# Weighing 20 gathered V rows on TensorE with diagonal matrices while the dense gates are spread

## The chip, the cores and the metric

The kernel runs on one NeuronCore of a Trainium2 chip. The metric is the device time of one execution in microseconds (us), the median over several. Times of single steps come from one profiled execution.

## What is computed

One layer of a decoder trunk over 512 tokens of width 1024, all in float32. The part that matters here is the last one, a layer of product-key experts. Each token picks 16 of 16384 experts in each of 8 heads, and every expert is one row of U and one row of V:

```python
u = peer_u[ib]
a = jax.nn.gelu(jnp.einsum('thkd,td->thk', u, tb), approximate=False)
vv = peer_v[ib]
return jnp.einsum('thk,thkd->td', gb * a, vv)
```

So a token's output is the sum over 128 picked experts of (gate times gelu of the dot product with its U row) times its V row. A layer norm over `ALPHA * x1 + (1 + gate2) * y` ends the layer.

## The kernel before

The first 370 us or so are the mixers, the first layer norm and the scores of the experts' keys. They are not touched by the change.

After that the 512 tokens are handled in two ways at once. The tokens of blocks 2 and 3 (the dense half, `DT` = 256 tokens) are multiplied with **all** experts on TensorE; the gates of the experts that a token did not pick are zero. The tokens of blocks 0 and 1 (the gathered half) get only their picked rows, which indirect DMAs issued by GpSimd bring from memory. A "row" below is one such gather: one expert row for each of 128 tokens, a tile of 128 x 1024 floats (0.524 MB). There are 16 groups `n` of 16 rows (8 heads by two blocks; block = `n % 2`), so 256 U rows and 256 V rows, numbered `16 * n + s`.

The dense half runs through three stages:

1. **U pass** (L1534): 128 blocks of experts are streamed by SyncE through four buffers (`stream`), multiplied, and ScalarE writes their gelu to `dense`.
2. **Spread** (`dense_weights` on VectorE, L1113; L803 on ScalarE; L1551 on TensorE): the gates of the 256 tokens, 4 tokens at a time (64 steps `q`), are spread into a key-by-key matrix. VectorE makes two one-hot tiles (L1122 and L1125), ScalarE multiplies the first by the gates (L803, one instruction a token), TensorE multiplies the two tiles (L1551), and VectorE multiplies the result from PSUM into `dense` (L1132, two steps `q` later). The tiles are double-buffered by `q % 2`: VectorE makes the tiles of step `q` once TensorE has done those of step `q - 2`. The matrices go to four PSUM banks, those of tensors `pc` and `pd`.
3. **V pass** (L1560): 128 blocks of V are streamed the same way and multiplied with `dense` into PSUM `pa` and `pb`.

The gathered half runs beside these on VectorE: `dot` (L1070) multiplies a U row with the tokens and sums, `weigh` (L1094) adds a V row times its weight to `yf`. In the loop `group(n)`, the dot of row `r` is followed by the weighing of row `r - LAG`, `LAG` = 24. `weights(n)` (L1078, L1081) forms the 16 weights of a group when its first V row comes; ScalarE's part of it is `bundle(n)`: a gelu of the group's dots and an exp for the group after it. Between the rows stand the stages of choosing experts (`select_stage`), four for each group, in the first 8 rows of a group once the dense half has its gates.

VectorE's order is written out: groups 1 to 8 beside the U pass, then `dense_weights` alone, then groups 9 on beside the V pass. So rows 0 to 143 are dotted and 0 to 119 weighed before the spread.

GpSimd issues the gathers in one order: U row `r`, then V row `r - 24`. U rows have 4 buffers, so the gather of U row `r` waits for the dot of row `r - 4`; V rows have 3, so that of V row `v` waits until row `v - 3` is used (semaphore `s_vu`). From row 232 (`TAIL`) on, when no U row is left, V rows have 7 buffers. GpSimd works its queue in order: a gather that waits holds back all behind it.

SyncE streams the dense blocks, one when the block four before it is used. After V block 64 it also loads 3.7 MB for the end of the layer. The kernel ends with `normalise2` and `finish` for the four token blocks on VectorE: block 0 (`yf[:, 0]`) after row 239, block 1 after row 255, and blocks 2 and 3 from `pa` and `pb`.

Of the kernel before, what the change touches and what calls it, by code (L numbers as in the profile page):

```python
# [23 lines left out]
ALU = mybir.AluOpType  # L24
ACT = mybir.ActivationFunctionType

P = 128
# [4 lines left out]
TOPK = 16  # L32
# [8 lines left out]
def build(nc, x, c, w_mod, b_mod, w_in, conv_w, gla_gate_up, gla_gate_bias, gla_norm_g, w_out,  # L41
# [21 lines left out]
    with ctx:  # L63
# [6 lines left out]
        def sem(name):  # L70
            return ctx.enter_context(nc.semaphore(name))
# [111 lines left out]
        turned_ = late[:, 0:3 * DT].rearrange("p (c t) -> p c t", c=3)  # L183
        hot2 = [late[:, o:o + 4 * P].rearrange("p (s n) -> p s n", s=4) for o in (3 * DT, 3 * DT + 4 * P)]
# [103 lines left out]
        s_wm = sem("dense_weighted")  # L288
        s_fin = sem("result_ready")
# [42 lines left out]
        LAST_DENSE = 8  # L332

# [144 lines left out]
        def _(pool):  # L478
# [93 lines left out]
            for row in range(TOPK * NF + LAG):  # L572
                n, s = divmod(row, TOPK)
                for j in load_at.get(row, []):
                    load_scores(j)
                if n < NF:
                    gather_u(n, s)
                if row >= LAG:
                    gather_v(*divmod(row - LAG, TOPK))
                if n == 2 and s < 12:  # L580
                    x1(s // 3, s % 3)
# [3 lines left out]
        def _(act):  # L585
# [211 lines left out]
            act.drain()  # L797
            for t in range(DT):
                q, i = divmod(t, 4)
                if i == 0:  # L800
                    act.wait_ge(s_mo, q + 1)
                hot = hot1[q % 2][:, i, :]
                nc.scalar.activation(hot, hot, ACT.Identity, bias=0.0,  # L803
                                     scale=turned_[:, 2, t:t + 1]).then_inc(s_ga, 1)
            for n in range(LAST_DENSE, NF):
                bundle(n)
# [9 lines left out]
        def _(dve):  # L816
# [280 lines left out]
            def group(n, first=0, last=TOPK):  # L1097

                for s in range(first, last):
# [3 lines left out]
                    if row >= 0:  # L1103
                        if row % TOPK == 0:
                            weights(row // TOPK)
                        weigh(row // TOPK, row % TOPK)
# [6 lines left out]
            def dense_weights():  # L1113

                dve.drain()
                dve.wait_ge(s_tre, 2)
                four = (P, 4, P)
                for q in range(DT // 4 + 2):
                    if q < DT // 4:
                        if q >= 2:  # L1120
# [6 lines left out]
                                                ALU.is_equal).then_inc(s_ohv, 1)  # L1127
                    if q >= 2:
# [81 lines left out]
        def _(pe):  # L1210
# [329 lines left out]
            for tb in range(2):  # L1540
                for c_ in range(3):
                    mm = nc.tensor.transpose(bank[tb][:, P * c_:P * (c_ + 1)], picked[:, c_, tb, :], ident[:, :])
                mm.then_inc(s_tr, 1)
            for t in range(DT):
# [3 lines left out]
                if t % 4 == 0:  # L1548
# [3 lines left out]
                                 hot1[q % 2][:, t % 4, :], start=True, stop=True).then_inc(s_gt, 1)  # L1552

            pe.wait_ge(s_wm, DT // 4)
# [45 lines left out]
```

## Time and profile before

| | |
|---|---|
| median of 3 runs | 1562.23 us (1560.86 to 1565.31) |
| the profiled execution, its own time | 1564.67 us |
| its span in the trace | 1562.5 us |
| busy share of the span: TensorE, VectorE, GpSimd, ScalarE | 88%, 76%, 43%, 17% |
| memory traffic | 474.07 MB, mean 303 GB/s |
| U pass of the dense half (end) | 894.9 us |
| spread | 912.8 to 1029.3 us |
| V pass on TensorE | 1029.5 to 1485.4 us |
| last V row weighed | 1533.4 us |

Positions are microseconds from the start of the span. Shares over the whole span mix stages with different limits; the table is only a map of the stages.

### The profile page before, as it was taken

What the parts mean: (1) busy time and instruction counts of PE and PEld (TensorE: products, weight loads), DVE (VectorE), ACT (ScalarE), POOL (GpSimd) and SP (SyncE); (2) the same over time, 40 slices, a digit from 0 to 9 for tenths busy, and PEclk for the clock granted to TensorE, in tenths of its full rate; (3) what the DMA queues carried; (4) which work ended last, traced back from release to release, by engine and by line L of the source; (5) the groups of instructions that cost most, each with busy time, mean ns of one, the idle gap of its engine ahead of it and who ended that gap; (6) DMA issues with size and microseconds to landing.
All of it is one profiled execution on the core that took longest, in us unless ns stands there. A gap on an engine that the chain in (4) does not pass through costs nothing.

```text
span 1562.5 us, 15816 instructions
## 1 busy us (share of the span) xinstructions
PE 1373.0 (88%) x5099; PEld 902.7 (58%) x5099; DVE 1191.9 (76%) x2284; ACT 266.1 (17%) x616; POOL 678.8 (43%) x578
## 2 busy tenths in 40 slices
PE   2999999989999999999999846689999969999900
PEld 2474677555478888888888735544444424444400
DVE  4640364767999999999999799996867767676688
ACT  1413001012112121212121247730000000000001
POOL 1003300235865454545555530035666655656670
PEclk9899999999999999999999979999999989999955
DMA  9954111459989999999999950059999999999982
GB/s 342 407 194 162 55 41 46 157 201 358 321 306 409 369 389 366 380 368 387 396 408 392 409 205 1 1 200 409 409 409 407 409 396 411 403 408 403 400 289 113
DMA packets 138919, 474.07 MB, mean 303 GB/s; under 512 B 15019, under 2 KB 30933, under 8 KB 134741
## 3 DMA queue, kind: packets, MB, share of 16 engines
q0 software_dynamic: 75648, 274.24, 45.9%
q1 hardware_dynamic: 59334, 194.65, 32.3%
q10 hardware_dynamic: 3856, 4.19, 0.7%
q8 instruction: 40, 0.66, 0.2%
q14 instruction: 41, 0.34, 0.1%
HBM read 464.64 MB, written 8.39 MB: 303 GB/s over the span
## 4 chain that ended last, share of the span: by engine, by line
DVE 39%; DMA 26%; PE 18%; issue 7%; DVEq 6%; POOL 3%; ACT 0%; POOLq 0%; ACTq 0%
DMA rings<-in_peer_v,idx 22%; DVE yf L1094 12%; PE pa L1269 7%; DVE rings L1070 5%; DVEq L1025 3%; POOL rings L500 3%; PE pb L1393 3%; DVE temps L1122 2%; DVE hT L1125 2%; DVE big L1132 2%; DMA rings<-in_peer_u,idx 2%; PE pb L1269 2%; DVE temps L997 1%; DVE temps L994 1%; DVE temps L1035 1%
## 5 line engine op out<-in xcount | busy, mean ns | idle before, releaser
L500 POOL DMA_INDIRECT rings<-in_peer_v,idx x256 | 298.9, 1168 | 479.4 <-DVE yf L1094 436.9
L500 POOL DMA_INDIRECT rings<-in_peer_u,idx x256 | 309.0, 1207 | 231.3 <-DVE idx L1005 100.0
L1094 DVE SCALAR_TENSOR_TENSOR yf<-rings,temps,yf 128x1024 f32<-128x1024 f32 x254 | 325.9, 1283 | 80.0 <-DMA rings<-in_peer_v,idx 75.8
L1070 DVE CUSTOM_DVE_ANT_0 rings<-rings,h2f 128x1024 f32<-128x1024 f32 x256 | 322.1, 1261 | 82.8 <-DMA rings<-in_peer_u,idx 82.4
L1560 PE MATMUL pa<-rings,big 128*128 128x512 f32 x256 | 121.9, 599 | 15.3 <-DMA rings<-in_peer_v 14.5
L1560 PE MATMUL pb<-rings,big 128*128 128x512 f32 x256 | 120.3, 592 | 0.0
L1560 PE MATMUL pa<-hT,big 128*128 128x512 f32 x256 | 120.3, 592 | 0.0
L1560 PE MATMUL pb<-hT,big 128*128 128x512 f32 x256 | 120.3, 592 | 0.0
L1269 PE MATMUL pa<-hT,big 128*128 128x256 f32 (+2 forms) x368 | 118.1, 478 | 0.0
L1534 PE MATMUL pc<-hT,rings 128*128 128x256 f32 x512 | 113.1, 379 | 0.0
L1534 PE MATMUL pb<-hT 128*128 128x256 f32 x512 | 113.1, 379 | 0.0
L1534 PE MATMUL pd<-hT 128*128 128x256 f32 x512 | 113.1, 379 | 0.0
L1534 PE MATMUL pa<-hT,rings 128*128 128x256 f32 x512 | 113.1, 379 | 0.0
L1534 PEld LDWEIGHTS pd<-hT 128*128 128x128 f32 x512 | 97.3, 190 | 13.2
L1534 PEld LDWEIGHTS pa<-hT,rings 128*128 128x128 f32 x512 | 97.3, 190 | 13.2
L1534 PEld LDWEIGHTS pb<-hT 128*128 128x128 f32 x512 | 97.3, 190 | 13.2
L1534 PEld LDWEIGHTS pc<-hT,rings 128*128 128x128 f32 x512 | 97.2, 190 | 13.2
L1269 PEld LDWEIGHTS pa<-hT,big 128*128 128x128 f32 (+1 forms) x368 | 69.1, 190 | 44.3 <-issue 37.1
L1560 PEld LDWEIGHTS pa<-rings,big 128*128 128x128 f32 x256 | 49.0, 192 | 77.1 <-issue 60.8
L803 ACT ACTIVATE temps<-temps,hT 128x128 f32<-128x128 f32 x256 | 81.7, 390 | 51.0 <-DVE temps L1122 51.0
L823 DVE SCALAR_TENSOR_TENSOR big<-big,siluc 128x2048 f32<-128x2048 f32 x24 | 56.4, 2351 | 38.4 <-DMA big<-in_w_mod 21.3
L1560 PEld LDWEIGHTS pb<-rings,big 128*128 128x128 f32 x256 | 48.7, 190 | 61.5 <-issue 61.5
(225 smaller groups left out, 1561.2 us busy)
## 6 DMA issues: line engine op xcount, KB each, us to landing
rings<-in_peer_ut SPq DMA_DIRECT2D x64, 512.0 KB, 6.8
hT<-in_peer_ut SPq DMA_DIRECT2D x64, 512.0 KB, 6.8
rings<-in_peer_v SPq DMA_DIRECT2D x64, 512.0 KB, 6.8
hT<-in_peer_v SPq DMA_DIRECT2D x64, 512.0 KB, 6.7
big<-in_w_mod SPq DMA_DIRECT2D x24, 1024.0 KB, 9.7
big<-in_w_in SPq DMA_DIRECT2D x12, 1024.0 KB, 5.7
big<-in_wq_tiles SPq DMA_DIRECT2D x8, 1024.0 KB, 8.4
big<-in_w_out SPq DMA_DIRECT2D x1, 4096.0 KB, 16.4
```

The lines of the kernel that those rows point to most:

```text
L500: pool.indirect_dma_start(ring, None, table[:, :], bass.IndirectOffsetOnAxis(ap=idx_col, axis=0)).then_inc(landed, 16)
L803: nc.scalar.activation(hot, hot, ACT.Identity, bias=0.0, scale=turned_[:, 2, t:t + 1]).then_inc(s_ga, 1)
L823: nc.vector.scalar_tensor_tensor(out=acc, in0=m_ring[:, i % 4, :], scalar=siluc[:, k:k + 1], in1=acc, op0=ALU.mult, op1=ALU.add).then_inc( ...
L1025: dve.drain()
L1070: nc.vector.tensor_tensor_reduce(out=u, in0=u, in1=h2f[:, n % 2, :], scale=1.0, scalar=0.0, op0=ALU.mult, op1=ALU.add, accum_out=dots[:, n ...
L1094: nc.vector.scalar_tensor_tensor(out=y, in0=v, scalar=coef, in1=y, op0=ALU.mult, op1=ALU.add).then_inc(s_vu, 1)
L1122: nc.vector.tensor_tensor(hot1[q % 2], iota[:, :].unsqueeze(1).to_broadcast(four), turned_[:, 0, 4 * q:4 * q + 4].unsqueeze(2).to_broadcas ...
L1125: nc.vector.tensor_tensor(hot2[q % 2], iota[:, :].unsqueeze(1).to_broadcast(four), turned_[:, 1, 4 * q:4 * q + 4].unsqueeze(2).to_broadcas ...
L1269: mm = nc.tensor.matmul(into, w[:, k, lo:lo + m], rhs, start=k == 0, stop=k == KC - 1)
L1393: mm = nc.tensor.matmul(mix_ps(b)[:, 512 * half:512 * (half + 1)], mixT[:, k, b * P:(b + 1) * P], wout[:, k, 512 * half:512 * (half + 1)], ...
L1534: mm = nc.tensor.matmul(u_bank(i)[:, 0:DT], experts[:, k, :], hT[:, 1, k, :], start=k == 0, stop=k == KC - 1)
L1560: mm = nc.tensor.matmul((pa, pb)[tb][:, 512 * half:512 * (half + 1)], dense[:, i, tb * P:(tb + 1) * P], stream[m % RS][:, 512 * half:512 * ...
```

## The change

Twenty V rows, 120 to 139 (the last 8 of group 7, of block 1, and the first 12 of group 8, of block 0), are no longer weighed by VectorE in the V pass. They are gathered during the spread and weighed by TensorE: ScalarE multiplies the identity by a column of weights (`diag`, double-buffered), and two matmuls of 512 columns with that diagonal matrix as the weights add the row to PSUM `pb` (rows 120 to 127) or `pa` (128 to 139), which are free in the spread. VectorE adds the two sums to `yf` with one `tensor_tensor` each, at steps 32 and 64. `weights(8)` moves from the V pass to step 4 of the spread, and `bundle(8)` on ScalarE from behind the spread to ahead of it. GpSimd's order is changed to match.

```diff
+        diag = [late[:, o:o + P] for o in (3 * DT + 8 * P, 3 * DT + 9 * P)]
...
+        SPREAD_AT = TOPK * (LAST_DENSE + 1)
+        BY_TENSOR = range(SPREAD_AT - LAG, SPREAD_AT - LAG + 20)
+        row_half_at = {2 + 3 * k + half: (row, half) for k, row in enumerate(BY_TENSOR) for half in range(2)}
+        last_of_group = TOPK * LAST_DENSE - 1
...
-                if row >= LAG:
+                if row == SPREAD_AT + RU - 1:
+                    for v_row in range(row - LAG, BY_TENSOR[-1] + 1):
+                        gather_v(*divmod(v_row, TOPK))
+                elif row >= LAG and not SPREAD_AT + RU <= row <= BY_TENSOR[-1] + LAG:
                     gather_v(*divmod(row - LAG, TOPK))
...
             act.drain()
+            bundle(LAST_DENSE)
             for t in range(DT):
...
+                if i == 3 and row_half_at.get(q + 1, (0, 1))[1] == 0:
+                    row = row_half_at[q + 1][0]
+                    if row > last_of_group:
+                        act.wait_ge(s_w8, 1)
+                    if row >= BY_TENSOR[0] + 2:
+                        act.wait_ge(s_vu, row - 1)
+                    n, s = divmod(row, TOPK)
+                    nc.scalar.activation(diag[row % 2], ident[:, :], ACT.Identity, bias=0.0,
+                                         scale=expof[:, n % 4, s:s + 1]).then_inc(s_dg, 1)
...
-                    if row >= 0:
+                    if row >= 0 and row not in BY_TENSOR:
...
+                def add_rows(b, rows_done):
+                    dve.wait_ge(s_vu, rows_done)
+                    nc.vector.tensor_tensor(yf[:, b, :], yf[:, b, :], (pa, pb)[b][:, :], ALU.add).then_inc(s_ya, 1)
...
+                    if q == 4:
+                        weights(LAST_DENSE)
+                        nc.vector.nop(nofuse=True).then_inc(s_w8, 1)
+                    if q == 32:
+                        add_rows((LAST_DENSE - 1) % 2, last_of_group + 1)
+                    if q == DT // 4:
+                        add_rows(LAST_DENSE % 2, BY_TENSOR[-1] + 1)
...
+            def weigh_row(row, half):
...
+                if half == 0:
+                    pe.wait_ge(s_dg, row - BY_TENSOR[0] + 1)
+                    pe.wait_ge(landed, 16 * times)
...
+                mm = nc.tensor.matmul((pa, pb)[n % 2][:, cols], diag[row % 2], v[:, cols],
+                                      start=row in (BY_TENSOR[0], last_of_group + 1),
+                                      stop=row in (last_of_group, BY_TENSOR[-1]))
+                if half == 1:
+                    mm.then_inc(s_vu, 1)
...
+                if t % 4 == 3 and q in row_half_at:
+                    weigh_row(*row_half_at[q])
+
+            pe.wait_ge(s_ya, 2)
             pe.wait_ge(s_wm, DT // 4)
```

Line numbers of the changed kernel differ from those of the kernel before: L1093, L1149, L1152 and L1166 on VectorE are the old L1070, L1122, L1125 and L1132; L1602 and L1614 on TensorE the old L1551 and L1560; L510 and L551 on GpSimd the old L500 and L541.

**GpSimd, at the start of the spread.** Before, around U row 147 (`rings<-in_peer_u,idx` is the gather of a U row, `rings<-in_peer_v,idx` that of a V row, `temps<-scores_d` a load of key scores):

```order
L500 DMA rings<-in_peer_u,idx 128x1024
L500 DMA rings<-in_peer_v,idx 128x1024
L500 DMA rings<-in_peer_u,idx 128x1024
L500 DMA rings<-in_peer_v,idx 128x1024
L541 DMA temps<-scores_d 128x256
L500 DMA rings<-in_peer_u,idx 128x1024
```

and now, from U row 147 on:

```order
L510 DMA rings<-in_peer_u,idx 128x1024
L510 DMA rings<-in_peer_v,idx 128x1024 x17
L510 DMA rings<-in_peer_u,idx 128x1024 x3
L551 DMA temps<-scores_d 128x256
L510 DMA rings<-in_peer_u,idx 128x1024 x14
L510 DMA rings<-in_peer_v,idx 128x1024
L510 DMA rings<-in_peer_u,idx 128x1024
```

The gathers of V rows 123 to 139 now stand in one run behind U row 147 and ahead of U row 148; then come 17 U rows (148 to 164) with no V row between them, and from V row 140 on the two alternate as before.

**TensorE, in the spread.** Before, the transposes of the gates are followed by the matmuls of the 64 steps, 4 each, with nothing between (`pc` and `pd` are the PSUM banks, in turn for two steps each):

```order
L1542 MATMUL pa<-ident,temps 128x128 x6
L1551 MATMUL pc<-temps,hT 128x128 x8
L1551 MATMUL pd<-temps,hT 128x128 x8
L1551 MATMUL pc<-temps,hT 128x128 x8
```

and now, in the same place (`pb<-rings,hT` is half a V row with a diagonal matrix):

```order
L1576 MATMUL pa<-ident,temps 128x128 x6
L1602 MATMUL pc<-temps,hT 128x128 x8
L1602 MATMUL pd<-temps,hT 128x128 x4
L1589 MATMUL pb<-rings,hT 128x512
L1602 MATMUL pd<-temps,hT 128x128 x4
L1589 MATMUL pb<-rings,hT 128x512
L1602 MATMUL pc<-temps,hT 128x128 x8
L1589 MATMUL pb<-rings,hT 128x512
```

A half row follows the gate matmuls of two steps out of every three, from step 2 to step 60.

**VectorE, at the end of the spread.** Before, the last product is followed by group 9, where each dot (two `ISA` rows of L1070) has a weighing (L1094) behind it, and the first stage of a choice (L1032 to L1036) follows the first pair:

```order
L1125 TENSOR_TENSOR hT<-iota,hT 128x512
L1132 TENSOR_TENSOR big<-big,pc 128x128x4
L1132 TENSOR_TENSOR big<-big,pd 128x128x4 x2
L1070 ISA rings,temps<-rings,h2f 128x1024
L1070 ISA temps 128x1
L1094 SCALAR_TENSOR_TENSOR yf<-rings,temps,yf 128x1024
L1032 MAX temps<-temps 128x8 x2
```

and now:

```order
L1152 TENSOR_TENSOR hT<-iota,hT 128x512
L1166 TENSOR_TENSOR big<-big,pc 128x128x4
L1142 TENSOR_TENSOR yf<-yf,pa 128x1024
L1166 TENSOR_TENSOR big<-big,pd 128x128x4 x2
L1093 ISA rings,temps<-rings,h2f 128x1024
L1093 ISA temps 128x1
L1055 MAX temps<-temps 128x8 x2
```

The second sum of TensorE's rows (L1142) stands ahead of the last two products, on which the V pass waits, and the weighings of the next 20 rows are gone.

## Rows read from the trace of the kernel before

**Rows 1.** the page: the chain that ended last, by line

```profile
DMA rings<-in_peer_v,idx 22%; DVE yf L1094 12%; PE pa L1269 7%; DVE rings L1070 5%; DVEq L1025 3%; POOL rings L500 3%; PE pb L1393 3%; DVE temps L1122 2%; DVE hT L1125 2%; DVE big L1132 2%; DMA rings<-in_peer_u,idx 2%; PE pb L1269 2%; DVE temps L997 1%; DVE temps L994 1%; DVE temps L1035 1%
```

**Rows 2.** windows: busy us of each engine, granted clock, DMA share, GB/s

```profile
core 0: us, PE busy (x) PEld busy (x) DVE busy (x) ACT busy (x) POOL busy (x), PEclk, DMA share, GB/s
...
912.80:1029.30 116.50, 75.38 (x512) 65.30 (x512) 115.44 (x192) 82.84 (x258) 2.72 (x3) 0.97 0.07 24
...
1050.00:1250.00 200.00, 200.00 (x467) 88.54 (x466) 145.71 (x253) 9.55 (x15) 122.40 (x99) 1.00 1.03 409
...
1480.00:1530.00 50.00, 5.44 (x13) 2.09 (x11) 41.79 (x44) 2.94 (x4) 32.74 (x27) 0.59 0.87 301
```

**Rows 3.** timeline of the end: start, length, engine, line

```profile
1485.30 1.10 POOL L500 DMA_INDIRECT rings<-in_peer_v,idx  x1 [2.57 <-DVE yf L1094]
...
1509.15 0.94 POOL L500 DMA_INDIRECT rings<-in_peer_v,idx  x1 [0.31 <-issue]
...
1511.34 22.11 DVE L1094 SCALAR_TENSOR_TENSOR yf<-rings,temps,yf 128x1024 f32<-128x1024 f32 x16
...
1524.85 1.08 POOL L500 DMA_INDIRECT rings<-in_peer_v,idx  x1 [0.30 <-issue]
```

**Rows 4.** GpSimd's gathers in the V pass: ns, first and last start

```profile
L500 POOL DMA_INDIRECT rings<-in_peer_u,idx x108: 933/976/1997, 1033.8 to 1481.7; - x108
L500 POOL DMA_INDIRECT rings<-in_peer_v,idx x107: 932/1175/1924, 1036.7 to 1480.0; - x107
...
DMA to landing us min/median/max: 5.3/10.2/16.9
```

**Rows 5.** timeline of one step of the spread

```profile
939.68 0.68 DVE L1122 TENSOR_TENSOR temps<-iota,hT 128x512 f32<-128x512 f32 x1
940.28 0.68 DVE L1125 TENSOR_TENSOR hT<-iota,hT 128x512 f32<-128x512 f32 x1
940.39 1.28 ACT L803 ACTIVATE temps<-temps,hT 128x128 f32<-128x128 f32 x4 [0.52 <-DVE temps L1122]
940.88 0.68 DVE L1132 TENSOR_TENSOR big<-big,pc 128x512 f32<-128x512 f32 x1
...
941.07 1.15 PE L1551 MATMUL pd<-temps,hT 128*128 128x128 f32 x8 [0.65 <-DVE hT L1125]
941.48 0.68 DVE L1122 TENSOR_TENSOR temps<-iota,hT 128x512 f32<-128x512 f32 x1
```

**Rows 6.** timeline of TensorE in the V pass

```profile
1036.46 1.88 PE L1560 MATMUL pa<-hT,big 128*128 128x512 f32 x4
1038.18 1.88 PE L1560 MATMUL pb<-hT,big 128*128 128x512 f32 x4
```

**Rows 7.** timeline of ScalarE behind the spread: a table load

```profile
1028.29 1.28 ACT L702 ACT_TABLE_LOAD   x1
```

**Rows 8.** one line of VectorE: the weights of a group

```profile
L1081 DVE SCALAR_TENSOR_TENSOR temps<-temps x16: 233/234/235, 368.1 to 1511.0; 128x16 f32<-128x16 f32 x16
```

**Rows 9.** one line of VectorE: a product with one side in PSUM

```profile
L1139 DVE TENSOR_TENSOR big<-pa,big x1: 1224/1224/1224, 1541.5 to 1541.5; 128x1024 f32<-128x1024 f32 x1
```

**Rows 10.** timeline of gathers beside the first tiles of the spread

```profile
913.81 1.08 POOL L500 DMA_INDIRECT rings<-in_peer_v,idx  x1 [0.31 <-issue]
913.99 0.68 DVE L1122 TENSOR_TENSOR temps<-iota,hT 128x512 f32<-128x512 f32 x1
```

**Rows 11.** the last gathers, from issue to landing

```profile
DMA to landing us min/median/max: 4.8/5.8/6.5
```

**Rows 12.** SyncE's loads of the V pass

```profile
L463 SPq DMA_DIRECT2D hT<-in_peer_v x62: 327/328/328, 1040.1 to 1471.7; - x62
...
DMA to landing us min/median/max: 5.0/6.8/24.7
```

**Rows 13.** windows around the start of the spread

```profile
917.00:919.00 2.00, 2.00 (x12) 2.00 (x11) 2.00 (x4) 1.48 (x5) 0.00 (x0) 0.56 0.92 320
919.00:921.00 2.00, 1.50 (x11) 1.12 (x9) 2.00 (x4) 1.48 (x6) 0.00 (x0) 1.00 0.60 242
```

More of the change, by code:

```diff
@@ L288, in build @@
         s_wm = sem("dense_weighted")
+        s_w8 = sem("weights_for_tensor_ready")
+        s_dg = sem("diagonal_of_weights_ready")
+        s_ya = sem("rows_of_tensor_added")
         s_fin = sem("result_ready")
@@ L804, in _ @@
                                      scale=turned_[:, 2, t:t + 1]).then_inc(s_ga, 1)
-            for n in range(LAST_DENSE, NF):
+                if i == 3 and row_half_at.get(q + 1, (0, 1))[1] == 0:
[7 more added lines that the diff above has]
+                                         scale=expof[:, n % 4, s:s + 1]).then_inc(s_dg, 1)
+            for n in range(LAST_DENSE + 1, NF):
                 bundle(n)
@@ L1543, in _ @@
                 mm.then_inc(s_tr, 1)
+            def weigh_row(row, half):
+                n = row // TOPK
+                cols = slice(512 * half, 512 * (half + 1))
+                v, landed, times = v_slot(row)
+                if half == 0:
+                    pe.wait_ge(s_dg, row - BY_TENSOR[0] + 1)
+                    pe.wait_ge(landed, 16 * times)
+                    if row == BY_TENSOR[0]:
+                        pe.wait_ge(s_tre, 2)
+                mm = nc.tensor.matmul((pa, pb)[n % 2][:, cols], diag[row % 2], v[:, cols],
[3 more added lines that the diff above has]
+                    mm.then_inc(s_vu, 1)
             for t in range(DT):
```

## Prediction

> **What bounds the kernel now.** I began with the page's chain of work that ended last: its largest part is the landing of gathered V rows (22%), and the weighing of these rows on VectorE (L1094) is another 12% [rows 1]. So the gathered half ends the kernel. Then the windows by stage [rows 2]. In the spread VectorE is busy for 115.4 of 116.5 us and memory moves 24 GB/s: a stage bound by VectorE, with an idle memory. In the V pass it is the other way round: 409 GB/s, the highest rate that any long window shows, and a DMA share of 1.03, while VectorE has 54 of 200 us to spare. TensorE is busy for all of that window too, so two things could end the stage: its own work, which is done 5.4 us into the last window, at 1485.4 [rows 2], and the gathers. The gathers are later: at 1485.3 the first of the last 25 V rows is issued, at 1524.9 the last, and the last weighing ends at 1533.4 [rows 3]. What follows (29.1 us of layer norms to 1562.5) the change does not touch.
>
> The pace of a gather in the V pass: GpSimd issues U rows from 1033.8 to 1481.7, and between these two 107 U rows and 107 V rows follow [rows 4]; 447.9 / 214 = 2.09 us a row. After the stream falls silent memory drops to 301 GB/s [rows 2] and gathers are issued every 1.59 us (16 of them from 1485.30 to 1509.15 [rows 3]): there GpSimd and VectorE set the pace.
>
> **The spread, part by part.** One step takes 1.80 us (939.68 to 941.48), three VectorE instructions 0.60 us apart without a gap [rows 5].
>
> TensorE. A 128x512 matmul is two records; four records start within 1.72 us [rows 6], so half a row costs 0.86 us. The gates of a step take 1.15 us [rows 5]. Over three steps, with two half rows: 3 x 1.15 + 2 x 0.86 = 5.17 us, under 5.40. The order inside matters too. Gates of the step shown end at 942.22, and VectorE needs them for the first tile two steps on, at 943.28: a slack of 1.06 us. The first half row ends at 943.08 instead of idle, so the next gates start 0.21 us late; the second half row makes the gates after it 0.42 us late; the step without a half row makes it good. The slack never goes below 0.6 us. I cost TensorE's 40 matmuls at nothing; if that cover is gone, every us is VectorE's wait, and 40 x 0.86 = 34 us would be the whole price.
>
> ScalarE. Four gate products take 1.28 us, then 0.52 us idle [rows 5]. A diagonal is an instruction of the same shape, about 0.32 to 0.39 us, once in three steps: nothing. Its wait for `s_vu` is for a row that TensorE finished several steps before. `bundle(8)` goes ahead of the loop: gelu, table load and exp after the last dot. It is about 2 us, most of it the table load of 1.28 us [rows 7], and ScalarE has nothing to do there until VectorE's first tile, some 2 us after that dot: nothing, and 2 us if it is not covered.
>
> VectorE is the bound, so its additions count in full: `weights(8)`, two small instructions (one is 0.23 us [rows 8]) with drains, 0.6 us; two sums of 128x1024 with one side in PSUM, 1.22 us each by the nearest row [rows 9]. Sum 3.1 us (between 2.6 and 4). Behind the second sum stand the last two products, for which the V pass on TensorE waits: it too starts 3.1 us late.
>
> GpSimd. V rows 123 to 139 are now issued in the spread, each when the row three before it is used, every 5.4 us. Issuing costs 1.08 us, beside a tile of 0.68 us on VectorE that is no longer than the others [rows 10, 5]; landing takes 5.8 us when the stream is silent [rows 11]; row `r + 3` is due some eight steps, 14.4 us, after row `r` is used. Hidden, with 7 us to spare. U row 148, behind them in the queue, waits for a dot that comes after the spread anyway.
>
> A rule speaks against this. The Trainium skill, in "SBUF — State Buffer", section "Who interferes with whom", says that a VectorE instruction with two inputs in SBUF contends with a GpSimd instruction that reads SBUF, and that the one that comes second is blocked for the whole instruction. Both tile instructions have two such inputs. The row of VectorE beside a gather shows no lengthening, so by the row the price is nothing; by the rule it would be a gather's 1.08 us on VectorE 17 times, 18 us.
>
> **The V pass.** Ahead of the last U gather, 16 V rows are gone from GpSimd's queue (124 to 139), and row 123, which stood 1.24 us ahead of U row 148: 16 x 2.09 + 1.2 = 34.7 us. This holds because the stream's share is set by TensorE's pace, not by the gathers: a row less gives back 2.09 us as long as the stream runs.
>
> Against that: for 17 U rows on end only the 4 U buffers hold gathers; the 3 V buffers stand empty. At best that costs nothing. At worst each of the four takes a loaded landing (10.2 us median [rows 4]), a dot (1.3 us, taken like the weighing beside it) and 0.3 us until the issue: 11.8 / 4 = 2.95 us a row, 0.86 more than now, for 16 rows 14 us. But a landing of 10.2 us belongs to more rows in flight; with the unloaded 5.8 us it is (5.8 + 1.6) / 4 = 1.85, below 2.09. Also, the choosing stages stand in the first 8 rows of group 9 and now have only dots between them. I take 4 us, nearer to nothing.
>
> So the last U row is issued at 1481.7 + 3.1 - 34.7 + 4 = 1454.1. Then 25 V rows follow. The stream still runs: its last load is issued at 1471.7 and lands 6.8 us later [rows 12], now 3.1 us later, at 1481.6. Until then (1481.6 - 1454.1) / 2.09 = 13.2 rows; the other 11.8 at 1.59 us take 18.8: last issue at 1500.4. Landing 5.8, weighing 1.3: 1507.5 in place of 1533.4. Gain 25.9 us.
>
> A second way to the same: 20 rows are 10.5 MB, 25.6 us at 409 GB/s. The stretch without the stream shrinks from about 47 us to 19 us, and it ran at 301 instead of 409: 28 x 0.26 = 7.4 us more. Less 3.1 and 4: 25.9.
>
> The profiled execution took 1564.67 us with this span, so its like would take 1538.8; it lies 2.4 us above the median. Against the median of 1562.23 the forecast is **1536.3, say 1536 us**.
>
> **The rivals.**
>
> 1. *Only the bytes count*: the end of the gathers moves by 25.6 us of transfer, the start by 3.1, and nothing is won in the tail. 22.5 us, 1540. For it: the V-only tail now shares the memory with the stream for over half its length. Against: the working above, but it rests on averages.
> 2. *The spread grows by more than its sum.* Where a record costs its 0.59 us and not 0.43, three steps take 3 x 1.15 + 4 x 0.59 = 5.81 us of TensorE, 0.41 more than VectorE's 5.40; 20 times is 8 us: 1544. Gathers that block VectorE for 18 us: 1554. Against: the paces in [rows 6, 10].
> 3. *No gain, since TensorE's V pass ends the kernel*: it ends at 1488.5, and the work behind it, which starts with the product at 1541.5 now [rows 9], takes 21.0 us: the end can't be before 1509.5. For no gain the V pass would have to be 53 us longer. The rows would have to be done before it; by the sum they end 19 us after it. Only a U-only stretch without any loss, and faster gathers, could come near, and that would still be faster, not the same. This can only bound the gain.
> 4. *Slower: TensorE's clock falls in the spread.* It starts at half clock: the granted clock is 0.56 from 917 to 919 and 1.00 from 919 to 921 [rows 13], after the 18 us between the U pass and the spread without a matmul; 0.50 is 1.2 GHz, 1.00 is 2.4. If the waits of `weigh_row` for a diagonal or a row left it at the lower level, three steps would take twice 5.17, 10.3 us in place of 5.4: 4.9 us for each row, 98 us for all 20: 1634. From 6 rows at half clock on (29 us) the change is slower. Against it: the spread ran at a mean of 0.97 with TensorE busy for 75 of 116.5 us [rows 2], and the change makes it busier.
>
> **How the numbers follow.** My sum 0.62; only bytes 0.15; spread longer by 8 to 18 us 0.13; slower by the clock or a like stall 0.04; a gain above 33 us, with no loss in the U-only stretch (4 us less) and a quicker tail (up to 4 us), 0.06. The unknown U-only term alone reaches from 1532 (nothing) to 1546 (14 us). The range 1529 to 1545 leaves out the longest spreads, the slow case and some of the large gains: 2 in 10. A difference of 0.3% (5 us) is about what the measurement can tell from none. Faster 0.94, same 0.02, slower 0.04: of the spread's cases even the 18 us one leaves 8 us.
>
> **What would show it.** The steps of the spread stay at 1.80 us and the spread ends near 1032.4; first TensorE block of the V pass near 1032.6. Memory shows about 90 GB/s in the spread. The V rows of the spread land well before their matmuls: no wait of TensorE for `rings`. U gathers 148 to 164 are issued every 2.1 to 2.5 us. The last V row is weighed near 1507, and TensorE's V pass ends near 1488. I am wrong if steps with half rows are longer than 1.80 us, if U rows alone come slower than 2.5 us, or if the tail of 25 V rows takes more than 50 us.

## The result and the profile after

The changed kernel takes 1539.66 us (median of 4 runs, 1537.7 to 1546.65), the kernel before 1561.55 us on the same chip (4 runs, 1556.74 to 1565.31): a ratio of 0.9869, with the interval 0.9847 to 0.9891. That is 20.5 us faster (17 to 24 by the interval, on 1562). The profiled execution of the changed kernel took 1538.74 us with a span of 1536.7.

The page's chain of work that ended last, by line:

```profile
DMA rings<-in_peer_v,idx 20%; DVE yf L1117 12%; PE pa L1303 7%; DVE rings L1093 6%; DMA rings<-in_peer_u,idx 4%; DVEq L1048 3%; PE pb L1427 3%; DVE temps L1149 2%; DVE hT L1152 2%; DVE big L1166 2%; PE pb L1303 2%; POOL rings L510 2%; DVE temps L1017 1%; DVE temps L1020 1%; PE pb L1291 1%
```

It reads like the one before [rows 1]: gathered V rows and their weighing still end the kernel, with 20% in place of 22%. U rows have doubled, from 2% to 4%.

Windows by stage, with the columns of [rows 2]:

```profile
core 0: us, PE busy (x) PEld busy (x) DVE busy (x) ACT busy (x) POOL busy (x), PEclk, DMA share, GB/s
912.80:1029.30 116.50, 99.34 (x586) 71.93 (x585) 115.83 (x193) 86.48 (x270) 25.63 (x18) 0.99 0.30 90
...
1048.00:1248.00 200.00, 200.00 (x468) 88.73 (x467) 143.34 (x257) 9.55 (x15) 117.81 (x99) 1.00 1.02 403
...
1300.00:1480.00 180.00, 180.00 (x421) 79.78 (x420) 120.08 (x169) 7.86 (x12) 109.75 (x89) 1.00 1.02 406
1480.00:1500.00 20.00, 4.00 (x10) 1.50 (x8) 17.62 (x21) 1.44 (x2) 11.40 (x11) 0.69 0.77 277
```

In the spread memory now moves 90 GB/s and no longer 24 [rows 2], TensorE is busy for 99.3 us and no longer 75.4, and VectorE is as full as before. The granted clock there is 0.99, the upper level of 2.4 GHz. In the V pass memory is about as full as before: 403 and 406 GB/s, against 409 [rows 2].

The spread in detail, around one step, with start, length, engine and line:

```profile
926.58 0.68 DVE L1149 TENSOR_TENSOR temps<-iota,hT 128x512 f32<-128x512 f32 x1
...
927.15 1.02 PE L1589 MATMUL pb<-rings,hT 128*128 128x512 f32 x2
...
928.01 1.10 PE L1602 MATMUL pc<-temps,hT 128*128 128x128 f32 x8
928.38 0.68 DVE L1149 TENSOR_TENSOR temps<-iota,hT 128x512 f32<-128x512 f32 x1
928.95 1.02 PE L1589 MATMUL pb<-rings,hT 128*128 128x512 f32 x2
...
930.18 0.68 DVE L1149 TENSOR_TENSOR temps<-iota,hT 128x512 f32<-128x512 f32 x1
...
930.75 1.52 POOL L510 DMA_INDIRECT rings<-in_peer_v,idx  x1 [3.88 <-PE pb L1589]
930.78 0.68 DVE L1152 TENSOR_TENSOR hT<-iota,hT 128x512 f32<-128x512 f32 x1
```

The first tiles of the steps start at 926.58, 928.38 and 930.18: 1.80 us apart, as in [rows 5], with half a row (two records of L1589) between the gates. GpSimd waits for TensorE to give a buffer free (3.88 us), as the prediction said. VectorE waited for TensorE hardly at all in the whole spread; its waits there are:

```profile
DVE temps L1149 <- PE pc L1602: 1.0, 1, 1.0
DVE big L1166 <- PE pc L1602: 0.2, 1, 0.2
```

And GpSimd's gathers of the spread landed in 4.7 to 6.3 us:

```profile
L510 POOL DMA_INDIRECT rings<-in_peer_v,idx x17: 932/1532/1537, 919.1 to 1007.6; - x17
...
DMA to landing us min/median/max: 4.7/4.9/6.3
```

The end of the kernel, which decided the size of the gain. The timeline of GpSimd and VectorE; what stands in brackets is the idle time ahead of an instruction and what ended it:

```profile
1450.44 1.67 POOL L510 DMA_INDIRECT rings<-in_peer_u,idx  x1 [0.30 <-issue]
...
1476.52 1.28 DVE L1117 SCALAR_TENSOR_TENSOR yf<-rings,temps,yf 128x1024 f32<-128x1024 f32 x1 [1.11 <-DMA rings<-in_peer_v,idx]
...
1477.96 1.28 DVE L1117 SCALAR_TENSOR_TENSOR yf<-rings,temps,yf 128x1024 f32<-128x1024 f32 x1 [0.15 <-DMA rings<-in_peer_v,idx]
...
1479.33 1.22 DVE L1173 TENSOR_TENSOR big<-yf,big 128x1024 f32<-128x1024 f32 x1
...
1485.17 6.84 DVE L1117 SCALAR_TENSOR_TENSOR yf<-rings,temps,yf 128x1024 f32<-128x1024 f32 x5
1487.22 1.43 POOL L510 DMA_INDIRECT rings<-in_peer_v,idx  x1 [5.86 <-DVE yf L1117]
...
1492.48 15.17 DVE L1117 SCALAR_TENSOR_TENSOR yf<-rings,temps,yf 128x1024 f32<-128x1024 f32 x11 [0.47 <-DVE yf L1117]
```

Up to 1479.33 VectorE waits for rows to land (1.11 and 0.15 us ahead of the last two weighings of block 0). From there on it is the other way round: VectorE does the layer norm of block 0 (L1173 and on) and then weighs 16 rows with a single pause of 0.47 us, and GpSimd stands for 5.86 us until VectorE gives a buffer free.

Five marks in the traces cut the span into stages. The third column is a later profile of the same changed kernel (its runs are told below); lengths in us:

| | before | changed | changed, again |
|---|---|---|---|
| spread starts (first tile) at | 912.8 | 909.7 | 913.4 |
| from there to the first U gather behind the spread | 121.0 | 121.4 | 121.5 |
| to the last U gather | 447.9 | 419.3 | 420.1 |
| to the layer norm of block 0 (row 239 is weighed) | 23.8 | 28.9 | 29.8 |
| to the end | 57.0 | 57.4 | 57.4 |

Two things stand in this table. The gain is made between the first and the last U gather, 28.6 and 27.8 us, and part of it is given back behind the last, 5.1 and 6.0 us. And the first row is no part of the change: up to the spread the programs do the same work, and in the traces of this study the spread starts anywhere from 907.7 to 913.4. The profile right after the change happened to start it 3.1 us early, so its span is 25.8 us shorter, but 22.7 from the start of the spread; the second profile gives 20.9 there, and the medians 20.5 and 22.2.

### The profile page after: what moved, and what is told of

It reads as the page before. It is cut to its first block, busy times and chain, and to the rows that moved or that the text cites. A ratio compares the mean times of both kernels' runs of the same rounds, so it can differ in the third digit from the quotient of the medians.

```text
span 1536.7 us, 15991 instructions
## 1 busy us (share of the span) xinstructions
PE 1398.2 (91%) x5179; PEld 912.2 (59%) x5179; DVE 1169.8 (76%) x2266; ACT 271.8 (18%) x636; POOL 675.7 (44%) x578
## 4 chain that ended last, share of the span: by engine, by line
DVE 40%; DMA 26%; PE 18%; issue 7%; DVEq 6%; POOL 3%; ACT 0%; POOLq 0%; ACTq 0%
DMA rings<-in_peer_v,idx 20%; DVE yf L1117 12%; PE pa L1303 7%; DVE rings L1093 6%; DMA rings<-in_peer_u,idx 4%; DVEq L1048 3%; PE pb L1427 3%; DVE temps L1149 2%; DVE hT L1152 2%; DVE big L1166 2%; PE pb L1303 2%; POOL rings L510 2%; DVE temps L1017 1%; DVE temps L1020 1%; PE pb L1291 1%
## 5 line engine op out<-in xcount | busy, mean ns | idle before, releaser
L510 POOL DMA_INDIRECT rings<-in_peer_v,idx x256 | 299.2, 1169 | 420.8 <-DVE yf L1117 305.4
L510 POOL DMA_INDIRECT rings<-in_peer_u,idx x256 | 305.8, 1194 | 268.1 <-DVE idx L1028 99.9
L1093 DVE CUSTOM_DVE_ANT_0 rings<-rings,h2f 128x1024 f32<-128x1024 f32 x256 | 320.7, 1256 | 86.0 <-DMA rings<-in_peer_u,idx 85.2
L1117 DVE SCALAR_TENSOR_TENSOR yf<-rings,temps,yf 128x1024 f32<-128x1024 f32 x234 | 303.1, 1295 | 74.5 <-DMA rings<-in_peer_v,idx 70.3
L1614 PE MATMUL pa<-rings,big 128*128 128x512 f32 x256 | 122.3, 600 | 14.7 <-DMA rings<-in_peer_v 13.0
L1614 PE MATMUL pb<-rings,big 128*128 128x512 f32 x256 | 120.3, 593 | 0.0
L1614 PE MATMUL pa<-hT,big 128*128 128x512 f32 x256 | 120.3, 592 | 0.0
L1614 PE MATMUL pb<-hT,big 128*128 128x512 f32 x256 | 120.3, 593 | 0.0
L1614 PEld LDWEIGHTS pa<-rings,big 128*128 128x128 f32 x256 | 49.1, 192 | 76.5 <-issue 62.7
L1614 PEld LDWEIGHTS pb<-rings,big 128*128 128x128 f32 x256 | 48.9, 191 | 61.6 <-issue 61.6
L1614 PEld LDWEIGHTS pa<-hT,big 128*128 128x128 f32 x256 | 48.7, 190 | 61.2 <-issue 61.2
```

The source lines that it names most:

```text
L510: pool.indirect_dma_start(ring, None, table[:, :], bass.IndirectOffsetOnAxis(ap=idx_col, axis=0)).then_inc(landed, 16)
L1093: nc.vector.tensor_tensor_reduce(out=u, in0=u, in1=h2f[:, n % 2, :], scale=1.0, scalar=0.0, op0=ALU.mult, op1=ALU.add, accum_out=dots[:, n ...
L1117: nc.vector.scalar_tensor_tensor(out=y, in0=v, scalar=coef, in1=y, op0=ALU.mult, op1=ALU.add).then_inc(s_vu, 1)
L1614: mm = nc.tensor.matmul((pa, pb)[tb][:, 512 * half:512 * (half + 1)], dense[:, i, tb * P:(tb + 1) * P], stream[m % RS][:, 512 * half:512 * ...
```

## The experiments

The experiments ran on three chips: the change once more, 10 and 24 rows and "not weighed" on one, the late rows with 12, seven buffers, "twice" and the first combined kernel on a second, "almost none" and the combined kernel with 10 late rows on a third. A ratio is always to the kernel before of the same chip, with its 95% interval; differences between kernels of different chips are taken from ratios where nothing else is said.

### The change once more, with more runs

No edit.

> The changed kernel unaltered, timed again. In the two profiles the spread began 3.1 us earlier after the change (909.7 against 912.8), in work that the change does not touch. If that is chance, the change itself is worth 25.8 - 3.1 = 22.7 us: a ratio of 0.9855 within 0.002, and a spread of 119 to 120 us here too. If the earlier start belongs to the change, 25.8 us: 0.9835 or less.

Measured: 1541.48 us (5 runs, 1536.89 to 1543.9) against 1562.16 (18 runs), ratio 0.9858 (0.9834 to 0.9881), which on 1562 is 22 us. With 0.9869 from the first runs the gain is 20.5 to 22.2 us, so my sum of 25.9 is too large by 4 to 5 us.

### 10 and 24 rows in place of 20

```diff
-        BY_TENSOR = range(SPREAD_AT - LAG, SPREAD_AT - LAG + 20)
+        BY_TENSOR = range(SPREAD_AT - LAG, SPREAD_AT - LAG + 10)
```

> Ten V rows by TensorE instead of twenty. If a row moved out of the V pass gives back its place among the gathers (2.09 us), less what the shorter stretch of U rows alone gives back (0.26 us a row): 18 us slower than with twenty, and 4 to 5 us faster than before. If what counts is the weighing on VectorE (1.28 us a row): 13 us slower than with twenty, 10 us faster than before.

```diff
-        BY_TENSOR = range(SPREAD_AT - LAG, SPREAD_AT - LAG + 20)
-        row_half_at = {2 + 3 * k + half: (row, half) for k, row in enumerate(BY_TENSOR) for half in range(2)}
+        BY_TENSOR = range(SPREAD_AT - LAG, SPREAD_AT)
+        row_half_at = {1 + 4 * (2 * k + half) // 3: (row, half) for k, row in enumerate(BY_TENSOR) for half in range(2)}
...
-                    if q == DT // 4:
+                    if q == DT // 4 + 1:
```

> All 24 rows that can be weighed before the next group's weights exist; a half row behind three steps of the spread out of four, so TensorE needs 4 x 1.15 + 3 x 0.86 = 7.18 us for 7.20 us of steps. If a row is worth 2.09 - 0.26 us and TensorE stays covered: 7 us faster than with twenty, steps still 1.80 us. If the weighing is what counts: 5 us faster. If the cover is used up (records of 0.59 us do not overlap): steps grow by 4 x 1.15 + 6 x 0.59 - 7.20 = 0.94 us in four, 15 us in all, and it is 8 us slower than with twenty.

Measured: 10 rows 1553.59 us, ratio 0.9946 (0.9926 to 0.9967), a gain of 8.4 us; 24 rows 1536.47 us, ratio 0.9832 (0.9810 to 0.9855), a gain of 26.2 us. The first lies between the two gains that I had written down (4 to 5 and 10 us), the second is 4 to 6 us more than with 20 rows. From 10 rows to 24 the gain grows by 17.8 us, 1.27 a row; by the two intervals it can be anything from about 0.9 to 1.6. A row is 0.524 MB, and at 409 GB/s [rows 2] that takes 1.28 us. So a row that leaves the V pass is worth about its bytes, and not the 2.09 us that lie between two gathers, nor the 1.83 that I had for it. "Only the bytes count" gives 9.7, 22.5 and 27.6 us for 10, 20 and 24 rows; measured are 8.4, 20.5 to 22.2, and 26.2.

By stages it is less simple. Between the first and the last U gather 10, 20 and 24 rows save 11.5, 28 and 35.1 us, which from 10 to 24 is 1.69 us a row; but the stretch from the last U gather to the layer norm of block 0 is 25.8 us long with 10 rows, 28.9 and 29.8 with 20, and 31.6 with 24, where it was 23.8. From 10 rows to 24 that gives back 0.41 us a row.

With 24 rows the last half row stands late enough that VectorE has to wait for it ahead of its second sum:

```profile
1028.92 1.22 DVE L1142 TENSOR_TENSOR yf<-yf,pa 128x1024 f32<-128x1024 f32 x1 [0.96 <-PE pa L1589]
```

That is 1 us of the 123.5 from the spread's start to the first U gather. Another 0.89 us is a wait near the start of the spread, where the first half row already stands at step 1 and TensorE's clock is still at the lower level (0.50 from 912.5 to 915, which is 1.2 GHz):

```profile
914.04 1.91 PE L1589 MATMUL pb<-rings,hT 128*128 128x512 f32 x2
...
917.16 0.69 DVE L1149 TENSOR_TENSOR temps<-iota,hT 128x512 f32<-128x512 f32 x1 [0.89 <-PE pd L1602]
```

The steps between these two waits take 1.80 us, but for the two with VectorE's own additions.

### The rows are gathered in the V pass, but not weighed

The kernel before, in which VectorE weighs only the first 8 of 1024 columns of V rows 120 to 139; the sums lack the rest of these rows. No byte is saved, but nearly all of VectorE's work of 20 weighings.

```diff
+                if 120 <= TOPK * n + s < 140:
+                    y, v = y[:, 0:8], v[:, 0:8]
```

> The kernel before, with V rows 120 to 139 gathered where they were, but only 8 of their 1024 columns weighed on VectorE (the others are left out). If the memory sets the pace of the V pass, the 20 x 1.15 us less on VectorE change nothing: within 3 us of before. If VectorE's work is what the change saved: 20 to 23 us faster.

Measured: 1559.79 us (10 runs), ratio 0.9990 (0.9977 to 1.0004): nothing that can be told from no change, although VectorE has 20 x 1.06 us less to do (1.28 down to 0.22). Its window of the V pass is full of transfers as before:

```profile
1050.00:1250.00 200.00, 199.38 (x465) 87.97 (x463) 129.51 (x249) 9.55 (x15) 118.88 (x99) 1.00 1.03 409
```

VectorE is down to 129.5 us from 145.7 [rows 2], memory stays at 409 GB/s. Taking weighings off VectorE is worth nothing there; taking the transfers out is.

### TensorE's part twice, and almost none of it

Every matmul of a half row made twice, so that the sums hold these rows twice:

```diff
-                mm = nc.tensor.matmul((pa, pb)[n % 2][:, cols], diag[row % 2], v[:, cols],
-                                      start=row in (BY_TENSOR[0], last_of_group + 1),
-                                      stop=row in (last_of_group, BY_TENSOR[-1]))
+                for again in range(2):
+                    mm = nc.tensor.matmul((pa, pb)[n % 2][:, cols], diag[row % 2], v[:, cols],
+                                          start=row in (BY_TENSOR[0], last_of_group + 1) and not again,
+                                          stop=row in (last_of_group, BY_TENSOR[-1]) and again == 1)
```

> The change, with each of TensorE's 40 half-row matmuls made twice (the 20 rows are added double). It asks how much cover the spread has. Three steps then need 4 x 0.86 us of rows and three times the gates, 1.00 us (the pace of their weight loads) to 1.15 us: 6.4 to 6.9 us against VectorE's 5.40. If the cover is what the forecast said, twenty times 1.0 to 1.5 us: the spread is 20 to 30 us longer than with the change and the whole about as slow as before (1560 to 1570). If TensorE has much more room than its rows show, no change.

And every half row cut to its first 8 columns, so that the sums lack the others:

```diff
-                cols = slice(512 * half, 512 * (half + 1))
+                cols = slice(512 * half, 512 * half + 8)
```

> The change, with TensorE's half rows cut from 512 to 8 columns (the other columns of the 20 rows are left out); all gathers, diagonals, waits and sums stay. If TensorE's rows in the spread are fully covered, as the forecast had it: within 2 us of the change, and the steps stay at 1.80 us. If they cost VectorE waits that are spread too thin to see: up to 8 us faster than the change.

Measured: twice 1554.06 us, ratio 0.9946 (0.9926 to 0.9966), so 12 to 14 us slower than the change; narrow 1541.06 us, ratio 0.9861 (0.9842 to 0.9881), the same as the change within 3 us. The traces are sharper: the first tiles of the first and the last step start 115.4 us apart in the narrow kernel and 115.3 in the change. So the 40 half rows cost nothing as they are, and once TensorE has more to do than VectorE, each microsecond of it counts. Three steps of the spread, when the matmuls are made twice:

```profile
950.29 1.05 PE L1603 MATMUL pd<-temps,hT 128*128 128x128 f32 x8
...
951.18 1.06 PE L1603 MATMUL pc<-temps,hT 128*128 128x128 f32 x8
...
951.38 0.69 DVE L1149 TENSOR_TENSOR temps<-iota,hT 128x512 f32<-128x512 f32 x1 [0.62 <-PE pd L1603]
...
952.07 1.88 PE L1590 MATMUL pb<-rings,hT 128*128 128x512 f32 x4
...
957.49 0.69 DVE L1149 TENSOR_TENSOR temps<-iota,hT 128x512 f32<-128x512 f32 x1 [0.62 <-PE pd L1603]
```

VectorE now waits 0.62 us for TensorE, and three steps take 957.49 - 951.38 = 6.11 us in place of 5.40. From the start of the spread to the first U gather it is 133.7 us, 12.3 more than with the change, where I had written down 20 to 30, and 1560 us or more for the whole. I took 1.00 to 1.15 us for the gates of a step. But 1.15 us is the length from their first start to their last end, and the next matmul starts before that end: here a step's gates hold TensorE for 951.18 - 950.29 = 0.89 us, and the rows behind them start 952.07 - 951.18 = 0.89 us after them. With it, 3 x 0.89 + 4 x 0.86 = 6.11 us, just what was measured, and by the same paces the change itself needs 3 x 0.89 + 2 x 0.86 = 4.39 of VectorE's 5.40 us.

### Seven buffers for the U rows that come alone

U rows 148 to 161 use the three idle V buffers too (the waits that go with it are left out here):

```diff
+        U_ONLY = range(SPREAD_AT + RU, SPREAD_AT + RU + 14)
...
+            if r in U_ONLY:
+                k = (r - U_ONLY[0]) % (RU + RV)
+                place = ("u", k) if k < RU else ("v", k - RU)
+                landed = s_ut[k]
```

> The change, with U rows 148 to 161 gathered into all 7 row buffers (the 3 of V stand empty in that stretch) and not only into the 4 of U. In the profile of the change U rows alone were issued every 2.35 us against 2.09 for the mixed stream: 17 x 0.26 = 4.4 us. If the 4 buffers are the cause: 3 to 4 us faster than the change, and the windows right after the spread go from 332 and 403 GB/s to about 400 and 409. If the choosing stages on VectorE, between which stand only dots, are the cause: 0 to 1 us.

Measured: a median of 1536.88 us, ratio 0.9837 (0.9817 to 0.9857). Five of its six executions took 1533.75 to 1540.44 us (their median is 1534.73), one took 6451 us, which I can't explain; the profile is of another execution. Against the change's 0.9858 to 0.9869 that is 3 to 5 us, with intervals that overlap, so the trace has to carry it. First the changed kernel, then the one with seven buffers, in 40 us from the first U gather behind the spread (which is at 1031.1 and 1029.2):

```profile
1031.10:1071.10 40.00, 40.00 (x95) 17.79 (x94) 28.84 (x75) 3.18 (x5) 19.68 (x19) 1.00 0.92 337
1071.00:1248.00 177.00, 177.00 (x414) 78.61 (x413) 129.46 (x227) 6.36 (x10) 106.29 (x89) 1.00 1.03 408
```

```profile
1029.20:1069.20 40.00, 40.00 (x90) 17.56 (x89) 31.90 (x83) 3.18 (x5) 21.80 (x19) 0.95 0.93 355
```

With four buffers the 17 U rows take 1071.1 - 1031.1 = 40 us, 2.35 us each, and memory falls to 337 GB/s where 408 is usual. With seven it is 355, still well short of the 400 that I had written down, so the buffers are only part of what slows this stretch. Counted from the first U gather, the dot of U row 165 starts after 49.1 us in place of 53.1 and 54.5, and the last U gather after 416.0 in place of 419.3 and 420.1. The loss in this stretch is real, and the 4 us that I took for it are about right.

### The last 12 V rows on TensorE as well

If VectorE sets the pace from row 239 on, then rows that TensorE takes from it there must shorten the kernel, though they save no byte. TensorE weighs the last 12 V rows into `pc` once its V pass is done, and VectorE does the token blocks in the order 0, 2, 3, 1 and adds that sum ahead of block 1.

```diff
+        LAST_ROWS = range(TOPK * NF - 12, TOPK * NF)
+        late_diag = [late[:, P * i:P * (i + 1)] for i in range(12)]
+        ends = [0, 2, 3, 1]
...
-            group(NF + 1, 0, LAG % TOPK)
...
+            group(NF, LAG % TOPK, LAG % TOPK + 4)
...
+            nc.vector.tensor_tensor(yf[:, 1, :], yf[:, 1, :], pc[:, :], ALU.add)
...
+            for i, row in enumerate(LAST_ROWS):
...
+                for half in range(2):
+                    cols = slice(512 * half, 512 * (half + 1))
+                    mm = nc.tensor.matmul(pc[:, cols], late_diag[i], v[:, cols],
+                                          start=i == 0, stop=row == LAST_ROWS[-1])
```

> The change, with the last 12 V rows (244 to 255) weighed by TensorE too, with 12 diagonals, into the PSUM of the gates, while VectorE normalises blocks 0, 2 and 3; block 1 comes last. If VectorE bounds the end from row 239 on (in both profiles 28.1 us from there to the last weighing, and 29.1 more to the end): 12 x 1.39 us less and one sum of 1.2 us more, 14 to 15 us faster than the change. If the landing of the last rows bounds it: TensorE can't end before 1505 to 1509, and with 10 us behind that the end moves by 15 us at most too, but by less than 8 if landings become slower than 1.7 us a row.

Measured: 1527.2 us (1525.95 to 1530.67), ratio 0.9776 (0.9759 to 0.9793), 12.5 to 14.3 us below the two medians of the change (another chip; by the ratios it is 13 to 14.5). VectorE and TensorE at the end:

```profile
1483.41 5.45 DVE L1127 SCALAR_TENSOR_TENSOR yf<-rings,temps,yf 128x1024 f32<-128x1024 f32 x4 [0.24 <-issue]
1488.95 1.22 DVE L1185 TENSOR_TENSOR big<-yf,big 128x1024 f32<-128x1024 f32 x1
...
1511.66 1.22 DVE L1250 TENSOR_TENSOR yf<-yf,pc 128x1024 f32<-128x1024 f32 x1
```

```profile
1489.00 20.84 PE L1640 MATMUL pc<-rings,hT 128*128 128x512 f32 x48 [1.85 <-DVE yf L1127]
```

The 12 rows take TensorE 20.84 us beside VectorE's layer norms; it is done at 1509.84, 1.8 us before VectorE comes for the sum. So what ended the changed kernel, from row 239 on, was VectorE's own work. 12 weighings at 1.38 us less one sum of 1.22 are 15.3 us, of which the medians show 12.5 to 14.3.

### All three together, and with 10 late rows

24 rows in the spread, seven buffers, and the last 12 rows; and the same with only the last 10:

```diff
-        LAST_ROWS = range(TOPK * NF - 12, TOPK * NF)
-        late_diag = [late[:, P * i:P * (i + 1)] for i in range(12)]
+        LAST_ROWS = range(TOPK * NF - 10, TOPK * NF)
+        late_diag = [late[:, P * i:P * (i + 1)] for i in range(10)]
...
-            group(NF, LAG % TOPK, LAG % TOPK + 4)
+            group(NF, LAG % TOPK, LAG % TOPK + 6)
```

> 24 rows in the spread, 7 buffers for U rows 148 to 161, and the last 12 rows by TensorE. If the three do not share a bound: 4 + 3 + 14 us, 1519 us. If the memory, now asked for less, hands the end of the kernel to TensorE's V pass (it ends near 1485 and the work behind blocks 2 and 3 and the last sum takes some 25 us): not below 1512, and the three together give less than their sum.

> As the kernel with all three edits, but 10 of the last rows by TensorE and not 12. There VectorE waited 5.0 us for TensorE's last rows at the very end. Two rows back to VectorE: 2.8 us more for it, 3.4 us less for TensorE. If that balance is the whole of it: 2 us faster, 1523 us. If the landing of the last rows holds TensorE: no change, and VectorE still waits over 2 us there.

Measured: 1525.51 us with 12 (ratio 0.9774, 0.9753 to 0.9795), hardly below the last experiment alone, where the plain sum of the three gives 1519; 1523.46 us with 10 (1521.51 to 1526.27, ratio 0.9756, 0.9736 to 0.9777), the fastest kernel here, though the two intervals overlap and the traces have to carry the difference. VectorE's sum of the late rows, first with 12 rows, then with 10:

```profile
1509.00 1.22 DVE L1281 TENSOR_TENSOR yf<-yf,pc 128x1024 f32<-128x1024 f32 x1 [5.03 <-PE pc L1671]
```

```profile
1507.19 1.22 DVE L1281 TENSOR_TENSOR yf<-yf,pc 128x1024 f32<-128x1024 f32 x1 [0.96 <-PE pc L1671]
```

TensorE's late rows, 12 of them, follow straight behind its V pass:

```profile
1486.48 1.88 PE L1658 MATMUL pb<-hT,big 128*128 128x512 f32 x4
1488.20 20.76 PE L1671 MATMUL pc<-rings,hT 128*128 128x512 f32 x48
```

Once the gathers end earlier, TensorE is the next bound: it can't begin with the late rows before its V pass is done, at 1488.2 and 1489.8 in these two kernels, and 12 of them take 20.8 us. VectorE waited 5.03 us for them, with 10 rows 0.96. What is left of the gathers' gain is then small.

## Why the prediction was right, and where it was not

Forecast were 1536 us, range 1529 to 1545; measured are 1539.66 and 1541.48. Direction and mechanism held, the gain was 4 to 5 us smaller than my 25.9. Step by step, with all that lies ahead of the spread left out, and the two profiles of the changed kernel in order:

1. **TensorE's 40 half rows hidden**: right. Steps stay at 1.80 us, and cutting the half rows to nothing wins nothing. There is more room than my sum of 5.17 us left; by the paces of the doubled matmuls it is 4.39.
2. **The spread 3.1 us longer**: right. TensorE's V pass starts 119.6 us after the spread instead of 116.7, +2.9. Up to the first U gather only 0.4 and 0.5 us are left of it, for 1.9 forecast (3.1 less the 1.2 of row 123). U row 148 used to stand behind V row 123, which waited for a weighing; now it waits for a dot only, and the weighing that I had not counted is another 1.3 us.
3. **ScalarE's diagonals, `bundle(8)`, and the gathers in the spread hidden**: right. Landing took 4.9 us, and nothing waited for a gather of the spread.
4. **16 rows less in the V pass, at 2.09 us, and 4 us lost in the U-only stretch**: right, as a sum: 29.4 us forecast, 28.6 and 27.8 measured. The 4 us were in part a guess, taken between nothing and 14 us; with seven buffers a loss of 3 to 4 us is seen apart.
5. **The tail of 25 V rows**: this is the step that failed. I had 13.2 of them at 2.09 us and 11.8 at 1.59, landing 5.8 and one weighing, in all 1.7 us more than before. Measured are 5.5 and 6.4 more. I had also named a tail of over 50 us as a sign that I am wrong. It doesn't tell, since my own sum gives 46.3 us from the last U gather to the last V gather and 53.4 to the end of the last weighing; measured are 48.6 and 49.5, and 57.2 and 58.1. The 25 rows have no common pace. The first nine (231 to 239) come as they land; then VectorE has 57.0 us of work of its own, before and after the change alike (57.4), which no faster transfer shortens. My own rows said so: the last 16 weighings of the kernel before are one block of 22.11 us without a gap, and they start at 1511.34, 2.19 us behind the gather of 1509.15 [rows 3], after which GpSimd issues nothing until one of them is done. The 1.59 us was the pace of gathers that ran ahead of it.

The first nine rows used to come when the stream had fallen silent. Now they share the memory with it for the whole stretch. From the last U gather to the layer norm of block 0, before and after:

```profile
1481.70:1505.50 23.80, 3.74 (x9) 1.33 (x7) 17.95 (x18) 1.50 (x2) 17.57 (x14) 0.65 0.85 288
```

```profile
1450.40:1479.30 28.90, 28.90 (x69) 12.89 (x68) 18.72 (x18) 1.50 (x2) 19.34 (x16) 1.00 1.01 400
```

288 GB/s before, 400 after, and TensorE busy for 3.7 us before and for all of it after. So the rows take 5.1 us longer (6.0 in the second profile). How it comes about, by the gathers of these nine rows, before and after:

```profile
L500 POOL DMA_INDIRECT rings<-in_peer_v,idx x9: 941/1097/1969, 1485.3 to 1498.1; - x9
...
DMA to landing us min/median/max: 4.4/6.0/6.3
```

```profile
L510 POOL DMA_INDIRECT rings<-in_peer_v,idx x9: 936/948/1607, 1454.7 to 1468.9; - x9
...
DMA to landing us min/median/max: 7.6/8.4/9.2
```

From the last U gather to the ninth V gather it was 16.4 us and is 18.4, and the ninth row landed in 6.0 us and lands in 9.1; its weighing takes the rest, 1.4 us both times. The rows of before would have given nearly this: nine rows at 2.09 us and a landing of 10.2 us, the median under load [rows 4], are 29.0 us, and 28.9 and 29.8 were measured. That it fits so well is partly luck, as this landing is 1 us too long and the weighing is left out. With that my sum is 1454.1 + 29.0 + 57.0 = 1540.1 of span against 1562.5: a gain of 22.4 us in place of 25.9, and 1539.8 on the median of 1562.23.

My second way went wrong at the same place. It added 7.4 us for the stretch that used to run at 301 GB/s. The memory does run fuller there now, but behind row 239 VectorE, not the memory, sets the end, so the fuller memory wins no time. That both ways gave 25.9 us was no check of either: they shared the 3.1 and 4 us and the idea of a tail that the gathers pace.

The other steps erred by less and in both directions: from the spread's start to the first U gather it came out 1.4 us better than forecast, between the U gathers 0.8 and 1.6 worse. The first profile's last weighing at 1507.7, where I had said 1507, is luck as well: that execution started its spread 3.1 us early, and the second one has it at 1513.1.

The rivals. **Only the bytes count** (0.15, 22.5 us, 1540) was the nearest, and its price of 1.28 us a row held at 10, 20 and 24 rows within their intervals. It is the same finding from the other side: in the changed kernel the memory is full until row 239 has landed, and behind it comes work that doesn't change. **The spread grows by more than its sum** (0.13): no, neither by TensorE nor by gathers that block VectorE. **TensorE's V pass ends the kernel**: not here, but it did bound what more could be won, as the 5.03 us wait of the combined kernel shows. **The clock falls**: no, it is granted at 0.99, and even with each matmul made twice 0.98 in the window from 912 to 1043.

## What to carry to other kernels

A stage in which the memory is idle can take transfers from one in which it is full; what that won here is about the bytes over the full rate, not the time between two transfers in the full stage, for what comes after lost the quiet it had. Before giving a tail one pace, ask of each part of it which engine is full: a block of instructions without a gap is a part that no earlier transfer shortens, and it is the next thing to take work from, as the 12 late rows showed. And compare stages from a mark just ahead of the change, since a profile's whole span can differ by some microseconds upstream of it.

## What the runs showed of the hardware

- The length of a group of matmuls is more than it costs: the gates of a step (eight records, 128x128) are 1.15 us long when TensorE had been idle and 1.05 when it had not, but what follows them without a wait starts 0.89 us after they do.
- GpSimd's gathers in the spread took a median of 1.53 us where the shortest took 0.93, while VectorE's first two tiles of a step stayed at 0.69 us or below, all 128 of them. By the rule of the Trainium skill that the prediction weighed ("SBUF — State Buffer", section "Who interferes with whom"), two instructions that contend block whichever comes second; VectorE's side shows nothing of it here. Whether the 0.6 us on GpSimd's side, about one tile, comes from it, no run here settles; nothing waited for it.
- Four gathers in flight beside the stream keep the memory at 337 GB/s and come 2.35 us apart; seven brought 355. The estimate of 1.85 to 2.95 us a row for this stretch held.
- A gathered row's landing depends on its neighbours: 4.9 us in the spread of the changed kernel, 10.2 us in the V pass of the kernel before [rows 4] (medians), for the same 0.524 MB. The Trainium skill, in "DMA: Bandwidth & Descriptors", section "Queues, rings and completion order", says that each DMA engine takes the queues that have work in turn, a packet at a time. This fits rows that come slower beside the stream, but the taking of turns itself isn't to be seen in these traces.
